# Layer 1's experts: the up step as three products of rounded and remainder parts

**Profile.** How to read it: one execution, slowest core, us unless ns; L and a number is a source line. 1 busy time by engine, 2 the same in 40 slices (tenths; PEclk the granted TensorE clock), 3 DMA queues, 4 the chain that set the end, 5 groups by cost and what they waited for, 6 DMA issues and landing times.

```text
span 2746.7 us, 48607 instructions
## 1 busy us (share of the span) xinstructions
PE 2625.8 (96%) x16791; PEld 2279.9 (83%) x16791; DVE 2259.3 (82%) x4474; ACT 1200.0 (44%) x2189; POOL 476.5 (17%) x428
## 2 busy tenths in 40 slices
PE   7999999888899999999999999999999999999998
PEld 5878887566788888888888887888979888888887
DVE  6478664999899999999999997797789877777676
ACT  5234442226854444444444445334526533333333
POOL 0000000003532333333332330000004211111010
PEclk9999999887999999999999999999999999999999
DMA  6523322554499999999999994333444699999985
GB/s 269 227 79 103 119 77 107 217 196 163 145 348 366 386 388 388 388 388 385 381 366 369 361 362 154 113 129 112 160 161 134 243 337 333 340 343 332 322 320 210
DMA packets 172367, 708.89 MB, mean 258 GB/s; under 512 B 17088, under 2 KB 50528, under 8 KB 124896
## 3 DMA queue, kind: packets, MB, share of 16 engines
q1 hardware_dynamic: 134480, 431.60, 42.5%
q0 software_dynamic: 37776, 275.83, 27.1%
HBM read 690.61 MB, written 16.65 MB: 257 GB/s over the span
## 4 chain that ended last, share of the span: by engine, by line
PE 84%; DVE 8%; DMA 4%; ACT 3%; issue 2%; SPq 0%; DVEq 0%; ACTq 0%
PE ps L969 83%; DMA ring<-in_w_mod 2%; DMA ring<-in_w_front 1%; DMA gate_scratch<-spill 1%; DVE hot L2803 1%; DVE elo L2274 0%; DVE hot L2800 0%; DVE loP L2343 0%; DVE gst L2498 0%; PE ps L1129 0%; DVE hot L2796 0%; DVE rs L2234 0%; ACT hiP L1672 0%; DVE topi L2685 0%; DMA mcst<-in_mixer_consts 0%
## 5 line engine op out<-in xcount | busy, mean ns | idle before, releaser
L894 POOL DMA_INDIRECT gbuf<-in_expert_rows,gidx x192 | 277.1, 1443 | 1095.7 <-DVE yg L2856 1079.0
L969 PE MATMUL ps<-h2a,ehi 128*128 128x320 f32 x2048 | 453.0, 309 | 0.0
L2186 ACT ACTIVATE ehi<-ring 128x1024 fp32r<-128x1024 f32 x256 | 271.1, 1059 | 396.3 <-PE ps L969 353.0
L2868 DVE TENSOR_TENSOR elo<-ring,ehi 128x1024 fp32r<-128x1024 f32 x256 | 313.6, 1225 | 138.9 <-ACT ehi L2186 136.3
L969 PE MATMUL ps<-ehi,wA 128*128 128x512 f32 x1280 | 376.5, 392 | 3.5 <-DVE wA L2903 3.5
L969 PE MATMUL ps<-h2b,ring 128*128 128x192 f32 x2048 | 358.9, 326 | 1.2 <-ACT act_ahead L2059 1.2
L969 PEld LDWEIGHTS ps<-h2a,ehi 128*128 128x128 f32 x2048 | 347.7, 188 | 10.3
L969 PEld LDWEIGHTS ps<-h2b,ring 128*128 128x128 f32 x2048 | 337.3, 190 | 10.7 <-issue 1.5
L969 PE MATMUL ps<-h2a,elo 128*128 128x320 f32 x1024 | 316.4, 309 | 0.0
L969 PEld LDWEIGHTS ps<-ehi,wA 128*128 128x128 f32 x1280 | 235.5, 188 | 53.8 <-DVE wA L2903 3.7
L2846 DVE SCALAR_TENSOR_TENSOR gbuf<-gbuf,h2n 128x1024 f32<-128x1024 f32 x192 | 234.1, 1219 | 27.2 <-DMA gbuf<-in_expert_rows,gidx 21.2
(11 more groups left out here) (447 smaller groups left out, 4814.4 us busy)
## 6 DMA issues: line engine op xcount, KB each, us to landing
ring<-in_experts SPq DMA_DIRECT2D x512, 512.0 KB, 6.7
ring<-in_w_mod SPq DMA_DIRECT2D x48, 1024.0 KB, 6.7
ring<-in_w_side SPq DMA_DIRECT2D x24, 1024.0 KB, 5.0
ring<-in_w_front SPq DMA_DIRECT2D x12, 1024.0 KB, 7.5
ring<-in_w_merge SPq DMA_DIRECT2D x16, 768.0 KB, 4.3
ring<-in_w_q SPq DMA_DIRECT2D x12, 1024.0 KB, 7.3
gate_scratch<-spill SPq DMA_DIRECT2D x40, 256.0 KB, 2.0
gateA<-gate_scratch SPq DMA_DIRECT2D x16, 640.0 KB, 8.5
```

The source lines that it names most:

```text
L894: pool.indirect_dma_start(gbuf[:, k % 2, :], None, a[f"expert_rows{l}"], bass.IndirectOffsetOnAxis(gidx[:, at:at + 1], 0)).then_inc(gather ...
L969: return pe.matmul(out, w, x, start=start, stop=stop, **k)
L2186: act.activation(ehi[:, 2 + k % 2, :], ring[:, (u + k) % RING, DM:2 * DM], ACT.Copy).then_inc(vhi_ready, 1)
L2868: v.tensor_tensor(elo[:, r, DM:2 * DM], ring[:, r, DM:2 * DM], ehi[:, 2 + b, :].bitcast(F32), ALU.subtract).then_inc(vlo_ready, 1)
```

**Timings so far.**

| | before |
|---|---|
| median of 3 runs | 2745.89 us (2743.76 to 2746.36) |
| profiled execution | 2748.51 us, span 2746.7 us |
| granted TensorE clock, mean | 0.98 |
| PE busy | 2625.8 us (96%) |
| DVE busy | 2259.3 us (82%) |
| ACT busy | 1200.0 us (44%) |
| PE on the chain that ended last | 84% |
| layer 1's experts, first to last product with `wB` | 2155.5 to 2728.6 us |
| 2250 to 2400 us: PE, DVE, ACT busy | 150.00, 120.68, 54.19 us |
| 2400 to 2600 us: PE, DVE, ACT busy | 200.00, 148.27, 67.85 us |

**Task.**

```python
        act = jax.nn.gelu(jnp.einsum('td,thkd->thk', tb, expert_u[idx]).astype(jnp.float32),
                          approximate=False)
        w = (gate * act).astype(tb.dtype)
        return jnp.einsum('thk,thkd->td', w, expert_v[idx])
```

**Change tried.** In layer 1 the tokens are stored rounded (`h2c` half 0) with a remainder (half 1), `u` is rounded by ScalarE into `ehi` and its remainder taken by VectorE into `elo`, and the up step becomes three fp32r products per block into one bank, as in layer 0. The copy `h2b` of the plain tokens stays for the routing stage; `h2c` half 0 is filled once the ahead units are done. In both layers the gated low part is one subtraction over all tokens where it was two; the last 64 tokens' rounded part is written a second time behind it by ScalarE. In layer 1 the rounded copy `wh` moves from VectorE to ScalarE. Some tiles move in SBUF.

```diff
-                            pe.wait_ge(u_in[v % RING], i * 16 + 16 * u_loads(l, k))
                             for c in range(KD):
-                                last = mm(o, ring[:, v % RING, c * P:(c + 1) * P], h2[:, c, :], c == 0, c == KD - 1)
+                                s_ = slice(c * P, (c + 1) * P)
+                                mm(o, hi[:, s_], h2[:, 0, c, :], c == 0, False)
+                                mm(o, hi[:, s_], h2[:, 1, c, :], False, False)
+                                last = mm(o, lo_[:, s_], h2[:, 0, c, :], False, c == KD - 1)
...
                     act.wait_ge(x_held, 16 * (l + 1))
+                    u_high(1, 0)
                     if not l:
-                        u_high(1, 0)
...
-                        if ahead and not l:
-                            u_high(k + 2, i)
-                        if not l:
-
-                            act.wait_ge(act_gated, i * RING + (k + 1))
-                            act.activation(wh[:, k % 2, :], actT[:, k % 2, :], ACT.Copy).then_inc(whi_ready, 1)
+                        if ahead and not is_ahead(l, k + 2):
+                            u_high(k + 2, i, RING - is_ahead(l, first))
+
+                        act.wait_ge(act_gated, i * RING + (ub + k + 1))
+                        act.activation(wh[:, k % 2, :], actT[:, k % 2, :], ACT.Copy)
+                        D = dense_tokens(l)
+                        act.activation(both[:, k % 2, 2 * D:2 * D + HALF], actT[:, k % 2, D - HALF:D], ACT.Copy).then_inc(whi_ready, 1)
...
-                        v.tensor_copy(h2[:, :, :], h2T[:, :, 0:w]).then_inc(h2_ready, 1)
+                        v.tensor_copy(h2b[:, :, :], h2T[:, :, 0:w]).then_inc(h2_ready, 1)
+                        link(v.tensor_copy(h2c[:, 1, :, :], h2T[:, :, 0:w]))
+                        v.tensor_tensor(h2c[:, 1, :, :], h2T[:, :, 0:w], h2c[:, 1, :, :].bitcast(F32), ALU.subtract)
...
-                        if l:
-                            link(v.tensor_tensor(w_, from_, g, ALU.mult))
-                            link(v.tensor_copy(wh[:, b, :], actT[:, b, :]))
-                        else:
-                            v.tensor_tensor(w_, w_, g, ALU.mult).then_inc(act_gated, 1)
-                            if ahead:
-                                u_low(k + 2, i)
-                            dve.wait_ge(whi_ready, i * RING + (k + 1))
-                        D = dense_tokens(l)
-                        for t_, to in ((slice(D - HALF, D), slice(0, HALF)), (slice(0, D - HALF), slice(HALF, D))):
-                            last = v.tensor_tensor(wl[:, b, to], actT[:, b, t_], wh[:, b, t_].bitcast(F32), ALU.subtract)
-                        last.then_inc(w_ready, 1)
+                        v.tensor_tensor(w_, from_ if l else w_, g, ALU.mult).then_inc(act_gated, 1)
+                        if ahead and not is_ahead(l, k + 2):
+                            u_low(k + 2, i, RING - is_ahead(l, first))
+                        dve.wait_ge(whi_ready, i * RING + (ub + k + 1))
+                        v.tensor_tensor(wl[:, b, :], actT[:, b, :], wh[:, b, :].bitcast(F32), ALU.subtract).then_inc(w_ready, 1)
...
                         dve.wait_ge(ahead_act, AHEAD)
+                        v.tensor_copy(h2c[:, 0, :, :], h2b[:, :, :]).then_inc(h2_ready, 1)
+                        u_low(1, 0)
```

More of the change, by code:

```diff
@@ L436, in build_program @@
         first = ExitStack()
-        h2b = sb("h2b", [P, KD, 192], on=first)
+        lend = ExitStack()
+        h2b = sb("h2b", [P, KD, 192], on=lend)
+        lend.close()
+        h2c = sb("h2c", [P, 2, KD, 192], F32R, on=first)
         idxB = sb("idxB", [P, 3, 192], on=first)
-        actB = sb("actB", [P, 2, 192], on=first)
-        wB = sb("wB", [P, 2, 384], F32R, on=first)
-        whB, wlB = wB[:, :, 0:192], wB[:, :, 192:384]
         act_ahead = sb("act_ahead", [P, IN_ROUTE, 192], on=first)
         first.close()
-        sb("first_space", [P, KD * 2 * DENSE + DM + NK // SLOTS], on=peer)
+        sb("first_space", [P, (2 * KD + 3 + IN_ROUTE) * 192], on=peer)
         h2n = sb("h2n", [P, DM], on=peer)
@@ L455, in build_program @@
         act_more = sb("act_more", [P, AHEAD - IN_ROUTE, 192], on=over)
+        actB = sb("actB", [P, 2, 192], on=over)
         over.close()
@@ L461, in build_program @@
         zeros = sb("zeros", [P, P], on=lend)
+        wB = sb("wB", [P, 2, 2 * 192 + HALF], F32R, on=lend)
+        whB, wlB = wB[:, :, 0:192], wB[:, :, 192:384]
         lend.close()
-        wA2 = sb("wA2", [P, 2, 2 * DENSE], F32R, on=over)
+        wA2 = sb("wA2", [P, 2, 2 * DENSE + HALF], F32R, on=over)
         whA, wlA = wA2[:, :, 0:DENSE], wA2[:, :, DENSE:2 * DENSE]
@@ L668, in peer_tiles @@
                 return h2a, idxA, gateA, actA, whA, wlA
-            return h2b, idxB, gateB, actB, whB, wlB
+            return h2c, idxB, gateB, actB, whB, wlB
         def gather_arrived(eng, l, n, i):
@@ L1535, in _ @@
                     pe.wait_ge(zero_ready, l + 1)
+                    if l:
+                        pe.wait_ge(h2_ready, 2)
                     nil = zeros[:, :].bitcast(BF16)
@@ L1549, in _, with up @@
                         clear(b)
-                    def up(k, i):
+                    def up(k, i, per=RING):
                         v, o = u + k, ps[:, 6 + k % 2, 0:D]
+                        pe.wait_ge(ulo_ready, i * per + (ups_before(l, k) + 1))
+                        hi, lo_ = ehi[:, k % 2, :], elo[:, v % RING, 0:DM]
                         if l:
-                            pe.wait_ge(u_in[v % RING], i * 16 + 16 * u_loads(l, k))
                             for c in range(KD):
-                                last = mm(o, ring[:, v % RING, c * P:(c + 1) * P], h2[:, c, :], c == 0, c == KD - 1)
-                        else:
-                            pe.wait_ge(ulo_ready, i * RING + (ub + k + 1))
-                            hi, lo_ = ehi[:, k % 2, :], elo[:, v % RING, 0:DM]
+                                s_ = slice(c * P, (c + 1) * P)
+                                mm(o, hi[:, s_], h2[:, 0, c, :], c == 0, False)
+                                mm(o, hi[:, s_], h2[:, 1, c, :], False, False)
+                                last = mm(o, lo_[:, s_], h2[:, 0, c, :], False, c == KD - 1)
+                        else:
                             for c in range(KD):
@@ L1579, in down @@
                             t_ = slice(tb * P, (tb + 1) * P)
-                            low = wl[:, k % 2, HALF + tb * P:HALF + (tb + 1) * P]
+                            low = wl[:, k % 2, t_]
                             for q, (w_, val) in enumerate(((wh[:, k % 2, t_], hi), (wh[:, k % 2, t_], lo_), (low, hi))):
@@ L1583, in down @@
                                     prev, last = last, mm(ps[:, 2 * tb + n, :], w_, val[:, n * 512:(n + 1) * 512], False, end and q == 2)
-                        for q, (w_, val) in enumerate(((both[:, k % 2, D - HALF:D], lo_), (both[:, k % 2, D - HALF:D + HALF], hi))):
+                        for q, (w_, val) in enumerate(((both[:, k % 2, D - HALF:D], lo_), (both[:, k % 2, 2 * D - HALF:2 * D + HALF], hi))):
                             for n in range(2):
@@ L1597, in turn @@
                             if not is_ahead(l, k + 1):
-                                up(k + 1, i)
+                                up(k + 1, i, RING - is_ahead(l, first))
                             down(k, i)
@@ L1612, in _ @@
                         if k < RING - 1:
-                            up(k + 1, NK // RING - 1)
+                            up(NK - RING + k + 1, 0)
                         down(k, NK // RING - 1, k == RING - 1)
@@ L2146, in _, with u_high @@
                     actT, wh = peer_tiles(l)[3:5]
-                    def u_high(k, i):
-                        act.wait_ge(u_in[(u + k) % RING], i * 16 + 16 * ((ub + k) // RING + 1))
+                    both = wB if l else wA2
+                    def u_high(k, i, per=RING):
+                        act.wait_ge(u_in[(u + k) % RING], i * 16 + 16 * u_loads(l, k))
                         if k >= 2 or not isinstance(i, int):
-                            act.wait_ge(a_ready, i * RING + (ub + k - 1))
+                            act.wait_ge(a_ready, i * per + ups_before(l, k - 1))
                         act.activation(ehi[:, k % 2, :], ring[:, (u + k) % RING, 0:DM], ACT.Copy).then_inc(uhi_ready, 1)
                     act.wait_ge(x_held, 16 * (l + 1))
+                    u_high(1, 0)
                     if not l:
-                        u_high(1, 0)
                         for parity in range(2):
@@ L2207, in _ @@
                     act.preload_act_table(ACT.Gelu)
-                    for first, n in ((0, AHEAD), (RING * AHEAD, NK // RING - 1 - AHEAD)) if l else ((0, NK // RING - 1),):
+                    for first, n in ((0, AHEAD - 1), (RING * (AHEAD - 1), 1), (RING * AHEAD, NK // RING - 1 - AHEAD)) if l else ((0, NK // RING - 1),):
                         with act.Fori(0, n) as i:
@@ L2808, in _, with u_low @@
```

(25 more changed lines are left out.)

**Outcome.** Slower: a run takes 1.2% more time than it did.

The changed kernel takes 2777.5 us (median of 4 runs, 2775.61 to 2780.56) against 2745.66 us for the kernel before in the same comparison: ratio 1.0118, 95% interval 1.0101 to 1.0136. It is slower by some 32 us.

A forecast was written before the change was run, and what follows sets the result against it. TensorE was taken to set the pace in layer 1's experts. 2746 + 10 (passes) + 14 (waits) + 4 (start) = 2774 us, rounded down for overlap to 2772 us, 8 in 10 between 2732 and 2797.

The forecast's parts named there:

- More, shorter passes are no gain: Layer 1's up steps: weight loads floor 24 passes at 112 to 119 ns each; 108 steps cost +3 to +19, say +10 us.
- The prediction's way to a faster kernel: Layer 1's up steps: weight loads hide wholly, saving 43 us; with 18 us of waits, about 2721 us; faster by over 0.2%: 0.19.
- Waits before the kept units: Down step before every fourth unit, which has no up step: 0.7 us more waiting in each of about 20 turns, +14 us.
- the remainder's place: VectorE in layer 1: the remainder of u, a 1.23 us operation, now stands between gating and the gated low part.
- one wide subtraction: VectorE's gated low part: the single wide subtraction gives back some 0.2 us against the added remainder operation.
- The stage's start: Start of layer 1's experts: preparing the token operand and the first unit adds about 4 us.
- Slack elsewhere: The last 12 turns and layer 0 have slack, so no added waiting was counted there.

**Why the prediction was right.**

The prediction was 2772 us, slower, for three reasons that it priced at +10, +14 and +4 us; the kernel measured 2777.5 us against 2745.66, ratio 1.0118 (1.0101 to 1.0136). In the words used here, the stage is layer 1's experts, from the first to the last down product; a turn is four units; a kept unit is one of the 20 (every fourth of the first 80) that have no up step in the stage, since its up results were computed ahead.

**The main cause.** The new work on `u` (ScalarE's rounding, VectorE's remainder, once per up step) holds up the gated weights, the down step's own operand, where a down step has only one other down step to hide behind: just before each kept unit. With the up step put back to 16 plain float32 passes and this work kept, the stage took 593.0 us; with the work taken out as well, 576.9 us. Those 16.1 us are the largest part of the stage's 600.1 - 573.1 = 27.0 us. In the last 12 turns, which have no kept unit, the same work cost nothing: a turn took 19.57 us with it and without it.

**More, shorter passes are no gain: right.** The prediction said that 24 passes of rounded operands (fp32r) cost more than 16 float32 ones, since a pass cannot be shorter than its weight load, +10 us in a range of 3 to 19. (Its upper end was worked out a little short: 24 x 119 ns is 2.86 us and not 2.84, which makes it +21.) The traces have 4.98 us a unit against 4.89, which over 108 units is 9.7 us. With the passes alone put back, the stage went from 600.1 to 593.0 us, 7.1 us, since TensorE's waits for the gated weights then grew from 21.5 to 23.8 us. The passes follow each other at 0.111 us, and with 128 token columns in place of 192 they still did, and a unit took 4.97 us. The Trainium skill, page "TensorE: Matmul & The Clock Gate", section "LDWEIGHTS (loading the stationary operand)", gives about P / 1.2 ns for P weight columns, which makes an estimate of 107 ns for 128. By that rule, the spacing of the loads in the trace agrees to 4 ns (a load's own record is 187 to 192 ns long, as the loads overlap). The section "Back-to-back issue gap" of the same page of the Trainium skill gives about 81 ns per pass at 128 moving columns; for these fp32r passes the trace does not agree, with 111 ns at 128 columns, and the measurement decides. The prediction's way to a faster kernel had passes at 0.094 us, a figure that none of its rows gives; the measured 0.111 us rules that way out.

**Waits before the kept units: right in place, a little low in size, wrong in one reason.** The prediction expected 0.7 us more in each of about 20 turns, 14 us. Measured by turns, it is 1.16 us less 0.27 us for the longer up steps, 0.89 us; over the stage, TensorE's weight loads waited 21.5 us for the gated weights where they had waited 4.3, 17.2 us more. Two of its statements do not hold in full. It named the remainder's place, between gating and the low part, as what makes the wait. That is what the trace shows last: ScalarE's copies were done at 2404.81 us, and VectorE, on the remainder, took up the low part at 2405.59. But with VectorE's order turned in the unit that stalls the stage lost only 3.6 us, with the kept unit turned too 6.1 us, and with both engines' order turned in every unit it grew to 660.8 us. So no order that was tried gave back more than 6.1 us, against 16.1 us with the work gone; what the rest hangs on, VectorE's remainder or ScalarE's rounding, stays open. And it had one wide subtraction giving back 0.2 us; instead the new form of the low part cost about 0.2 us a turn (3.8 us in the stage), since VectorE now waits 0.58 us for two copies on ScalarE (0.35 and 0.24 us) where it had made its own in 0.26 us. With the split of `u` and the new passes taken out in layer 1 and this form left in, the kernel took 2750.6 us, ratio 1.0011 (1.0002 to 1.002).

**The stage's start: +4 forecast, 1.9 seen.** From the last `hot` product of the routing to the first down product took 2155.5 - 2149.2 = 6.3 us before and 2155.6 - 2147.4 = 8.2 us after. VectorE's own queue sets it: the token operand, the first unit's remainder and the next unit's remainder now stand ahead of its first low part. Without the split of `u` it was 6.5 us.

**Slack elsewhere: right.** The last 12 turns grew by their longer up steps alone (19.57 to 19.92 us a turn), and layer 0's up products spanned 918.9 us against 917.8.

The sum holds up: 9.7 (passes) + 17.2 (waits) + 1.9 (start) = 28.8 us, where 28 was forecast. The spans differ by 27.1 us, and the changed kernel's profiled execution had come to the stage 1.8 us earlier, which makes 28.9 us. In part that closeness is luck: the waits were forecast 3 us too low and the start 2 us too high, and the two misses nearly cancel. (The experiments' steps of 7.1, 16.1 and 3.8 us also add up to the stage's 27.0 us, but they would in any case, since each kernel is compared with the next.)

**What to carry to other kernels.**

Splitting an operand in two makes three shorter passes out of two longer ones. That saves TensorE time only where three of the short ones, none shorter than its weight load, take less than the two: at 192 columns three fp32r passes (0.33 us) replaced two float32 ones (2 x 0.166 us) and won nothing, while two other engines got one more large operation each. Before adding work to in-order engines, look not at their mean busy share (VectorE was at 74% from 2400 to 2600 us before the change) but at the shortest stretch in which their result is due. And when a wait is taken away by turning the order of one engine, see where it comes back: here it moved to the next unit through the other engine's queue.

**What the runs showed of the hardware that was not expected.**

In the changed kernel TensorE's granted clock was at its lower level as the stage began. Windows of TensorE (start and end, length, busy and count, granted clock, DMA share, GB/s):

```profile
2148.00:2150.00 2.00, 0.00 (x0) 1.00 0.40 117
...
2152.00:2154.00 2.00, 2.00 (x11) 0.50 0.25 98
2154.00:2156.00 2.00, 2.00 (x15) 0.92 0.00 0
```

0.50 is 1.2 GHz of 2.4. TensorE had stood still for 2.27 us (until 2150.25), with bursts of work before and after. Before the change the idle time at this place was 1.16 us and the clock stayed at 1.00. The idle time alone does not decide it: all six experiments' kernels stood still for 2.26 or 2.27 us at this place, and in five of them the clock stayed at 1.00 from 2142 to 2162 us, in one of these with TensorE busy for only 1.74 of the 4 us from 2150 to 2154.

In the changed kernel the lower clock made the first up step some 1.5 us longer and still cost nothing at the stage's start, for the first down product waited for VectorE's low part anyway:

```profile
2155.23 0.35 DVE L2907 TENSOR_TENSOR wB<-actB,wB 128x192 fp32r<-128x192 f32 x1
2155.64 0.73 PE L972 MATMUL ps<-ehi,wB 128*128 128x512 f32 x2
```

With the clock at 1.00 and VectorE's order turned at one unit in four, the start took 8.3 us too, and TensorE was idle for its last 1.5 us. In the kernel with 128 token columns the clock fell later, about 2 us after TensorE had started again, and stayed down over the first down step, and there it did cost:

```profile
2154.00:2156.00 2.00, 2.00 (x14) 0.62 0.35 141
```

It was at 0.50 from 2156 to 2160 us; the first turn took 19.95 us, the next one 18.14. Three passes of 128 columns took 0.64 us there (loads at 2155.12 and 2155.76), 0.213 us each against 0.111 at 1.00: the time from one weight load to the next nearly doubled as the granted clock halved.
